# Sliding-window values as weights in two column halves, gates turned behind them, probabilities copied earlier in the tick

### Which function is being tuned?

```python
proj = hn @ w_in[layer]
(aq, ak, av, bq, bk, bv, iq, ik, iw, cq, gate) = jnp.split(proj, split_points, axis=-1)
oa = sliding_window_sink_attention(aq, ak, av, sinks[layer], rel_bias)   # heads of 64
ob = indexed_sparse_attention(bq, bk, bv, iq, ik, iw, rel_bias)          # 4 heads of 128
oc = memory_cross_attention(cq, mk, mv)                                  # 4 heads of 128
y = jnp.concatenate([oa, ob, oc], axis=-1) * jax.nn.silu(gate)
h = h + y @ w_out[layer]
...
# in sliding_window_sink_attention, for each of the 16 heads
p = jnp.exp(logits - m)
denom = jnp.sum(p, axis=-1, keepdims=True) + jnp.exp(sink - m)
probs = (p / denom).astype(v.dtype)
out = jnp.einsum('bcgrqk,bckgd->bcqgrd', probs, vb)
```

### What was edited?

The values are now the weights and the transposed probabilities are streamed: each matmul gives 64 rows of the transposed output, and the two heads of a pair write the two halves of the 128 partitions. Two pairs go together, in four goes. The gate, divided by the softmax sum, is made and transposed by itself (`y`, then `yaT`), and multiplied with the transposed output; its high and low parts come from that product in operations of 256 columns. ScalarE copies the probabilities to `PT` ahead of the high parts of the memory rows in the tick. Core of the diff:

```diff
-A_V_AT = [T_3B + 4 + 2 * j for j in range(PAIRS - 2)] + [T_MK + 1, T_MK + 5]
-A_Y_AT = [T_3B + 5 + 2 * j for j in range(PAIRS - 2)] + [T_MK + 3, T_MK + 7]
+GOES = PAIRS // 2
+A_G_AT = [T_3B + 4 + 4 * g for g in range(GOES - 1)] + [T_MK + 1]
+A_V_AT = [T_3B + 6 + 4 * g for g in range(GOES - 1)] + [T_MK + 4]
+A_P_AT = [t + 1 for t in A_V_AT]
+A_Y_AT = [t + 2 for t in A_V_AT]
...
+        yaT = at("yaT", [P, 2 * P], F32, X + 8 * KB)
...
 (ScalarE; the loop over pairs stood behind the memory rows' high parts)
+                for j in range(PAIRS):
+                    if n == A_T_AT[j]:
+                        act.wait_ge(s.a_turned, j + 1)
+                        if j >= 2:
+                            act.wait_ge(s.a_out, j // 2)
+                        act.activation(PT[:, j % 2, :], bank[6], ACT.Copy).then_inc(s.a_copied, 1)
+                for g in range(GOES):
+                    if n == A_V_AT[g]:
+                        act.wait_ge(s.g_turned, g + 1)
+                        if g >= 1:
+                            act.wait_ge(s.y_low, 2 * g)
+                        act.activation(yaT[:, :], bank[7][:, 256:512], ACT.Copy).then_inc(s.g_copied, 1)
+                    if n == A_Y_AT[g]:
+                        act.wait_ge(s.ya_made, g + 1)
+                        act.activation(yT_hi[0][:, 2 * g:2 * g + 2, :].rearrange("p a b -> p (a b)"), yaT[:, :], ACT.Copy)\
+                           .then_inc(s.y_high, 2)
                 if MEM_AT <= n < MEM_AT + 4:
...
 (VectorE)
-                for j in range(PAIRS):
-                    if n == A_Y_AT[j]:
-                        y_low(j, j + 1)
+                for g in range(GOES):
+                    if n == A_P_AT[g]:
+                        dve.wait_ge(s.g_copied, g + 1)
+                        dve.wait_ge(s.a_out, g + 1)
+                        dve.tensor_tensor(yaT[:, :], bank[7][:, 0:2 * P], yaT[:, :], ALU.mult).then_inc(s.ya_made, 1)
...
-                for j in range(PAIRS):
-                    if n == A_V_AT[j]:
-                        dve.wait_ge(s.a_probs, j + 1)
-                        dve.reciprocal(rec[:, 2 * j:2 * j + 2], den[:, 2 * j:2 * j + 2]).then_inc(s.a_rec, 1)
...
-                        dve.wait_ge(s.a_out, j + 1)
...
-                        for e in range(2):
-                            cols = slice(CHUNK * e, CHUNK * e + CHUNK)
-                            gated(j, cols, bank[7][:, cols], 2 * j + e, e == 1)
+                for g in range(GOES):
+                    if n == A_G_AT[g]:
+                        heads = slice(4 * g, 4 * g + 4)
+                        dve.wait_ge(s.a_probs, 2 * g + 2)
+                        dve.reciprocal(rec[:, heads], den[:, heads]).then_inc(s.a_rec, 1)
+                        if g == 0:
+                            dve.wait_ge(s.own_evac, 3)
+                        else:
+                            dve.wait_ge(s.g_turned, g)
+                        dve.wait_ge(s.a_rec, g + 1)
+                        carry()
+                        shares = rec[:, heads].rearrange("p (c o) -> p c o", o=1).to_broadcast([P, 4, CHUNK])
+                        dve.tensor_tensor(chunks(y[:, :, :].rearrange("p a b -> p (a b)"), 4), chunks(gsc[:, 2 * P * g:2 * P * g + 2 * P], 4),
+                                          shares, ALU.mult).then_inc(s.g_made, 1)
+                    if n == A_Y_AT[g]:
+                        dve.wait_ge(s.y_high, 2 * g + 2)
+                        parts = [t[0][:, 2 * g:2 * g + 2, :].rearrange("p a b -> p (a b)") for t in (yT_lo, yT_hi)]
+                        dve.tensor_tensor(parts[0], yaT[:, :], parts[1].bitcast(F32), ALU.subtract).then_inc(s.y_low, 2)
...
 (TensorE)
-                for j in range(PAIRS):
-                    if n == A_Y_AT[j]:
-                        y_turn(j)
...
-                for j in range(PAIRS):
-                    if n == A_V_AT[j]:
-                        pe.wait_ge(s.a_copied, j + 1)
-                        if j == 0:
+                for g in range(GOES):
+                    if n == A_V_AT[g]:
+                        pe.wait_ge(s.a_copied, 2 * g + 2)
+                        if g == 0:
                             pe.wait_ge(s.bqT_ready, 1)
                         else:
-                            pe.wait_ge(s.y_low, j)
-                        for e in range(2):
+                            pe.wait_ge(s.ya_made, g)
+                        values_of = slice(CHUNK * (g // 2), CHUNK * (g // 2) + CHUNK)
+                        for i in range(2):
                             for b in range(2):
-                                last = pe.matmul(bank[7][:, CHUNK * e:CHUNK * e + CHUNK], PT[:, j % 2, P * (2 * e + b):P * (2 * e + b) + P],
-                                                 av[:, b, CHUNK * (j // 4):CHUNK * (j // 4) + CHUNK], start=b == 0, stop=b == 1)
+                                for e in range(2):
+                                    last = pe.matmul(bank[7][CHUNK * e:CHUNK * e + CHUNK, P * i:P * i + P], av[:, b, values_of],
+                                                     PT[:, i, P * (2 * e + b):P * (2 * e + b) + P], start=b == 0, stop=b == 1)
                         last.then_inc(s.a_out, 1)
+                        pe.wait_ge(s.g_made, g + 1)
+                        turn(bank[7][:, 256:512], [y[:, i, :] for i in range(2)], s.g_turned)
...
-                        pe.wait_ge(s.y_low, PAIRS + h)
+                        if h == 0:
+                            pe.wait_ge(s.ya_made, GOES)
+                        else:
+                            pe.wait_ge(s.y_low, PAIRS + h)
```

More of the change, by code:

```diff
@@ L303, in __init__ @@
         self.a_rec = sem("a_rec")
+        self.g_made = sem("g_made")
+        self.g_turned = sem("g_turned")
+        self.g_copied = sem("g_copied")
+        self.ya_made = sem("ya_made")
         self.a_turned = sem("a_turned")
@@ L670, in y_high @@
             def y_high(m):
-                act.wait_ge(s.y_turned, m + 1)
+                act.wait_ge(s.y_turned, m - PAIRS + 1)
+                if m == PAIRS:
+                    act.wait_ge(s.y_low, PAIRS)
                 act.activation(yT_hi[m // 8][:, m % 8, :], bank[7][:, 256 + P * (m % 2):256 + P * (m % 2) + P], ACT.Copy)\
@@ L723, in _ @@
                     own_gate(3)
-                for j in range(PAIRS):
-                    if n == A_Y_AT[j]:
-                        y_high(j)
                 for h in range(BH):
@@ L878, in _ @@
                         act.wait_ge(s.c_turned, c + 1)
-                        act.wait_ge(s.a_out, PAIRS)
+                        act.wait_ge(s.a_out, GOES)
                         act.activation(PT[:, c, :], bank[6], ACT.Copy).then_inc(s.c_copied, 1)
@@ L1125, in y_free @@
             def y_free(m):
-                if m >= 2:
-                    dve.wait_ge(s.y_turned, m - 1)
+                if m < PAIRS + 2:
+                    dve.wait_ge(s.g_turned, GOES)
+                else:
+                    dve.wait_ge(s.y_turned, m - PAIRS - 1)
             def residual(i):
@@ L1190, in _ @@
                         y_low(13 + 2 * c, 14 + 2 * c)
-                for j in range(PAIRS):
-                    if n == A_V_AT[j]:
-                        dve.wait_ge(s.a_probs, j + 1)
-                        dve.reciprocal(rec[:, 2 * j:2 * j + 2], den[:, 2 * j:2 * j + 2]).then_inc(s.a_rec, 1)
-                        y_free(j)
-                        if j == 0:
+                for g in range(GOES):
[4 more added lines that the diff above has]
+                        if g == 0:
                             dve.wait_ge(s.own_evac, 3)
-                        dve.wait_ge(s.a_out, j + 1)
-                        dve.wait_ge(s.a_rec, j + 1)
+                        else:
+                            dve.wait_ge(s.g_turned, g)
+                        dve.wait_ge(s.a_rec, g + 1)
                         carry()
-                        for e in range(2):
-                            cols = slice(CHUNK * e, CHUNK * e + CHUNK)
-                            gated(j, cols, bank[7][:, cols], 2 * j + e, e == 1)
+                        shares = rec[:, heads].rearrange("p (c o) -> p c o", o=1).to_broadcast([P, 4, CHUNK])
[5 more added lines that the diff above has]
+                        dve.tensor_tensor(parts[0], yaT[:, :], parts[1].bitcast(F32), ALU.subtract).then_inc(s.y_low, 2)
                 for h in range(BH):
@@ L1489, in y_turn @@
             def y_turn(m, count=1):
-                pe.wait_ge(s.y_done, m + count)
+                pe.wait_ge(s.y_done, m - PAIRS + count)
                 for i in range(m, m + count):
```

### Where does the old version spend its time?

How to read it: one execution, slowest core, us unless ns; L and a number is a source line. 1 busy time by engine, 2 the same in 40 slices (tenths; PEclk the granted TensorE clock), 3 DMA queues, 4 the chain that set the end, 5 groups by cost and what they waited for, 6 DMA issues and landing times.

```text
span 452.3 us, 6341 instructions; the slowest of 8 cores (448.5 to 452.3 us)
## 1 busy us (share of the span) xinstructions
PE 438.7 (97%) x2258; PEld 370.7 (82%) x2258; DVE 338.9 (75%) x647; ACT 271.8 (60%) x412; POOL 86.3 (19%) x43
## 2 busy tenths in 40 slices
PE   6999999999999999999999999998999999999993
PEld 6888888888898888888888887787899988888872
DVE  2497756355289999999999987466977575588894
ACT  3657738345177666666676676557763544677882
POOL 0000000004304655566556521000000000000000
PEclk9899999999999999999999999999999999999998
DMA  6577864524068899999899867867069436999912
GB/s 152 164 245 233 247 164 150 188 74 136 13 191 274 276 319 325 320 270 298 274 290 325 270 185 182 224 172 237 0 203 295 134 93 188 297 343 342 338 73 93
DMA packets 36780, 97.24 MB, mean 215 GB/s; under 512 B 4556, under 2 KB 7372, under 8 KB 36748
## 3 DMA queue, kind: packets, MB, share of 16 engines
q1 hardware_dynamic: 32780, 89.88, 63.2%
q10 hardware_dynamic: 3968, 6.95, 6.0%
HBM read 94.97 MB, written 1.58 MB: 213 GB/s over the span
## 4 chain that ended last, share of the span: by engine, by line
PE 78%; DMA 7%; DVE 7%; ACT 3%; issue 3%; SPq 1%; POOL 1%; ACTq 0%; DVEq 0%; POOLq 0%
PE bank L1335 21%; PE bank L1337 20%; PE bank L1339 20%; DVE w_lo L965 4%; DMA w_raw<-w_stream 4%; PE bank L1395 3%; ACT w_hi L650 2%; PE bank L1486 2%; PE bank L1441 2%; PE bank L1442 2%; PE bank L1443 2%; PE bank L1534 2%; DMA w_raw_own<-w_stream 2%; DMA x_gained<-x_turned 2%; PE bank L1522 1%
## 5 line engine op out<-in xcount | busy, mean ns | idle before, releaser
L650 ACT ACTIVATE w_hi<-w_raw 128x512 fp32r<-128x512 f32 (+2 forms) x124 | 101.0, 821 | 58.7 <-PE bank L1339 31.1
L965 DVE TENSOR_TENSOR w_lo<-w_raw,w_hi 128x512 fp32r<-128x512 f32 (+2 forms) x102 | 91.5, 909 | 35.7 <-ACT w_hi L650 35.6
L1335 PE MATMUL bank<-w_hi,hn_hi 128*128 128x512 f32 (+2 forms) x304 | 104.9, 379 | 0.1
L1337 PE MATMUL bank<-w_lo,hn_hi 128*128 128x512 f32 (+2 forms) x304 | 102.9, 373 | 0.0
L1339 PE MATMUL bank<-w_hi,hn_lo 128*128 128x512 f32 (+2 forms) x304 | 102.9, 373 | 0.0
L1335 PEld LDWEIGHTS bank<-w_hi,hn_hi 128*128 128x128 f32 x304 | 57.1, 188 | 10.7 <-DVE w_lo L965 0.5
L1339 PEld LDWEIGHTS bank<-w_hi,hn_lo 128*128 128x128 f32 x304 | 57.1, 188 | 10.2
L1337 PEld LDWEIGHTS bank<-w_lo,hn_hi 128*128 128x128 f32 x304 | 57.2, 188 | 9.6
L610 POOL TENSOR_TENSOR w_lo<-w_raw,w_hi 128x1024 fp32r<-128x1024 f32 (+1 forms) x22 | 52.0, 2362 | 63.8 <-DVE w_lo L965 33.0
L1335 PE MATMUL bank<-hn_hi,w_hi 128*128 128x512 f32 x124 | 40.1, 396 | 2.9 <-DVE hn_lo L944 2.9
L1337 PE MATMUL bank<-hn_lo,w_hi 128*128 128x512 f32 x124 | 39.8, 394 | 0.0
(11 more groups left out here) (216 smaller groups left out, 736.4 us busy)
## 6 DMA issues: line engine op xcount, KB each, us to landing
w_raw<-w_stream SPq DMA_DIRECT2D x57, 512.0 KB, 6.0
w_raw<-w_stream SPq DMA_DIRECT2D x64, 256.0 KB, 4.9
x_gained<-x_turned SPq DMA_DIRECT2D x15, 512.0 KB, 7.2
w_raw_own<-w_stream SPq DMA_DIRECT2D x14, 512.0 KB, 5.7
w_raw_out<-w_stream SPq DMA_DIRECT2D x12, 512.0 KB, 7.4
w_raw_early<-w_stream SPq DMA_DIRECT2D x9, 512.0 KB, 6.9
w_raw_early<-w_stream SPq DMA_DIRECT2D x16, 256.0 KB, 5.7
w_raw_idx<-w_stream SPq DMA_DIRECT2D x5, 512.0 KB, 5.3
```

Of the source, the lines that this page charges most:

```text
L650: act.activation(w_hi[:, n % NW, 0:w], raw, ACT.Copy).then_inc(s.w_high, 1)
L965: dve.tensor_tensor(dst, raw, hi.bitcast(F32), ALU.subtract).then_inc(s.w_low_dve, 1)
L1335: pe.matmul(d, hi, r, start=start, stop=False, skip_group_check=mixed)
L1337: pe.matmul(d, hi, r, start=False, stop=False, skip_group_check=mixed)
```

### What were the times without the change?

| what | value |
|---|---|
| time, median of 3 runs | 471.96 us (470.42 to 495.57) |
| the profiled execution, own time | 454.06 us |
| its span, slowest core | 452.3 us (cores 448.5 to 452.3) |
| granted TensorE clock, mean of each core | 0.992 to 0.996 |
| busy: PE, PEld, DVE, ACT, POOL | 438.7, 370.7, 338.9, 271.8, 86.3 us |
| the chain that ended last | PE 78%, DMA 7%, DVE 7%, ACT 3%, issue 3% |
| HBM read | 94.97 MB, 213 GB/s over the span |

### Faster or slower?

Change in run time: -0.79%.

| | before | after |
|---|---|---|
| time, median of 9 runs | 456.19 us (452.67 to 495.57) | 451.07 us (449.50 to 452.49) |
| ratio after / before | | 0.9921, 95% interval 0.9903 to 0.9940 |
| profiled execution, own time | 454.06 us | 451.07 us |
| its span, slowest core | 452.3 us | 449.3 us |
| PE, DVE, ACT busy | 438.7, 338.9, 271.8 us | 436.5, 337.7, 272.2 us |

The kernel became 0.8% faster, about 3.6 us; the interval of the ratio makes that 2.7 to 4.4 us. Executions of about 470 us and more are left out of the ratio, since in those recorded core by core a die ran at a lower granted clock.

What follows compares the result with a forecast made beforehand. The prediction took TensorE to set the pace where the change acts. Value matmuls and waits summed to 1.3 + 2.5 = 3.8 us saved, giving 468.3 us, range 464.5 to 472.5.

Steps and rivals of the forecast that it cites:

- The level: Whole kernel's time after the change: predicted 468.3 us, range 464.5 to 472.5.
- The difference: Whole kernel: 1.3 us from value matmuls plus 2.5 us from waits, 3.8 us less, under one per cent.
- TensorE sets the pace in this stretch: Where the change acts, TensorE streams B values and memory rows almost without a gap, sliding heads' small matmuls between; no size.
- The value matmuls: Sliding heads' 64 value records, about 6.5 us before, take 5.2 us if column halves overlap as row halves do: gain 1.3 us.
- the price of one record: A value record alone, streaming 128 f32 columns, was taken to cost about 109 ns; without overlap 64 take 7.0 us.
- The allowance for overlap: Logits' row halves, twelve 256-column records in 0.98 us, 82 ns each instead of 109, applied to the values' column halves.
- The waits: TensorE's stops ahead of value matmuls (2.0 and 1.2 us) and output transposes (1.1 us): 2.5 of 4.3 us gained.
- The copies of the probabilities ahead of the memory rows: Copies ahead of the memory rows' high parts shorten TensorE's waits before value matmuls; part of the 2.5 us, no own size.
- Gates turned from a product two ticks old: Gate transposes use a product ready two ticks earlier, shortening TensorE's wait; part of the 2.5 us, no own size.
- The rival, 476 us: Column halves don't overlap, 0.5 us more; four goes' stops, 4 us more; slower by over 2% had chance 0.03.

### Why was the prediction wrong in level and in its terms, and near in the difference because two errors cancelled?

The measured outcome is 0.8% less time, ratio 0.9921 (0.9903 to 0.9940), 3.6 us at 455 us. **Main cause:** the value matmuls, which load weights of 64 columns instead of 128. TensorE paid 101 ns for each of the 64 records before and pays 64 ns after, 2.2 us less in all when the late start of each group is counted in. This was tested in the changed kernel with one head's matmuls placed behind the other's, where a group of 16 records and two transposes took 1.36 us. With 128 columns loaded instead of 64 and nothing else changed it took 1.92 us, the stretch from the query transposes to the memory keys grew from 57.2 to 59.0 us on every core, where the kernel before has 59.9, and the time went from 0.9946 to 0.9982 of the time before. The two intervals of time just overlap, so the stretch is the stronger evidence. A load of 128 columns also writes 128 output partitions instead of 64; no run parts the two.

Point by point:

- **The level.** This is the step that failed and put the result, 451.07 us, outside the range. The prediction took 3.8 us off 471.96 us and gave 468.3 us (the sum is 468.2), in a range of 464.5 to 472.5. The 471.96 us was the median of only three executions, all of them above 470 us (to 495.57 us); five of six later ones of the same kernel took 452.67 to 456.19 us, and the profiled one, at 454.06 us, had been in view. In the end the kernel before stood at a median of 456.19 us over nine executions.
- **The difference.** 3.8 us were forecast and 3.6 us measured, 0.8% both times. The direction was right; the size is luck: the value matmuls brought about 1.3 us more than forecast (2.2 and 0.4 us against 1.3), and the waits about 2.0 us less (0.9 us, of which 0.4 came back, against 2.5). These terms make 3.1 us. Between cores without the late weight tile before and without a stop ahead of the memory keys after, the way from the query transposes to the last memory-key matmul became 3.2 us shorter.
- **TensorE sets the pace in this stretch.** Right. The stretch from the query transposes to the memory keys went from 59.9 to 57.0 us, and nothing behind the memory keys moved.
- **The value matmuls: 1.3 us expected, through column halves overlapping as row halves do.** Wrong in the mechanism and too small. The term failed at the price of one record: 256 columns were read to cost 109 ns, and 128 f32 columns were taken for the same. In this kernel an f32 matmul leaves two records, and one record of 128 columns costs little more than a quarter of a 512-column one's 0.23 us, 57 ns. With the halves hardly alternating it cost 67 ns, and alternating brought only 3 ns more. The allowance for overlap was also read from the length of the logits' twelve records, 0.98 us; the next instruction starts 0.91 us after the first of them (302.10 to 303.01), 76 and not 82 ns a record. What had made the old record dear was its 128-column load, whether 64 or 128 columns were streamed behind it (0.81 us for eight either way). Counted from where the next projection matmul would have started, values took 8 x 0.82 = 6.6 us before and take 4 x 1.10 = 4.4 us after, 2.2 us less.
- **A term that the sum left out.** Behind each bundle of small matmuls the second projection matmul starts about 0.09 us later than usual (0.32 instead of 0.23 us behind the first). Eight value bundles became four, about 0.36 us. No run changed the number of bundles alone.
- **The waits: 2.5 of 4.3 us expected.** Too large. The 4.3 us were the slowest core's, and 1.6 us of its weight-load waiting and the 1.2 us of matmul waiting were one and the same stop, behind a weight tile that had come late on that core. One other core has such a stop there, of 0.63 us. Beside it all eight have two smaller ones, which the change removed: about 0.3 us ahead of the first values and 0.6 us ahead of the first gated product, 0.9 us. Part came back: 0.4 us for the last pair's softmax on every core, and 0.2 to 1.4 us ahead of the memory keys on four of the cores.
- **The copies of the probabilities ahead of the memory rows.** The prediction counted them into the gain. With this part alone the kernel before took 1.0007 (0.9971 to 1.0043) of its time: the stop moved from the values to the gated product. Taken out of the changed kernel, it left the way from the query transposes to the last memory-key matmul at 92.1 instead of 92.4 us. It is a trade, not a gain.
- **Gates turned from a product two ticks old.** Right that this frees TensorE, and worth more than it looked: with the gates turned one tick earlier, TensorE stood 3.9 us on one core for the product and 1.7 us for the copy of the turned gates, a wait that only this run has, and the kernel took 1.0072 of the time before.
- **The rival, 476 us, from halves that don't overlap and a stop of 1 us at each of the four groups.** Its first half came true without its price, as the records were cheap anyway; its second half did not come.

Two of these readings in the records of the slowest core of the kernel before (start, length, line, in brackets the idle time and its releaser). First the one stop that both a matmul's and its weight load's record show, then the projection matmul behind the logits' twelve records:

```profile
314.12 1.10 PE L1522 MATMUL bank<-av,PT 128*128 128x64 f32 x8 [1.16 <-ACT PT L869]
...
314.12 0.97 PEld L1522 LDWEIGHTS bank<-av,PT 128*128 128x128 f32 x8 [1.58 <-ACT PT L869]
```

```profile
302.10 0.98 PE L1598 MATMUL bank<-kz_split,w_lo 64*128 64x256 f32 x12
303.01 0.50 PE L1335 MATMUL bank<-w_hi,hn_hi 128*128 128x512 f32 x1
```

On the six cores without the late tile the terms of the stretch up to the memory keys, read from the distances between projection matmuls, add up: 1.6 us from six pairs' values in three groups (6 x 0.82 against 3 x 1.10), 0.3 us from three bundles fewer, 0.9 us of stops, 2.8 of the 2.9 us seen. What the whole kernel gained beyond that, 3.6 against 2.9 us, lies within the interval of the ratio (2.7 to 4.4 us), and no run takes it apart.

The Trainium skill's page "TensorE: Matmul & The Clock Gate", section "LDWEIGHTS (loading the stationary operand)", says that a weight load's time goes by its columns, P / 1.2 ns, whatever the contraction depth. An estimate from that figure is 107 ns for 128 columns and 53 ns for 64. The runs agree for the wide load: 101 to 111 ns a record with 128 columns loaded. With 64 the record sits at 64 to 67 ns, above both that estimate and the 57 ns that its 128 streamed columns take at the projection's rate.

The Trainium skill's page "TensorEngine Tiling (Array Packing)", section "Key Properties", says that different tiles can load and multiply in parallel. For column halves with f32 operands this case shows almost none of it: 1.02 us for 16 records with the halves alternating between matmuls, 1.07 us without. The measurement decides here.

### What carries over to other kernels?

When a small f32 matmul has one narrow and one wide operand, price both roles from rows of the trace. Here a record cost 101 ns with 128 columns loaded and 64 streamed, and 64 ns with the roles swapped, so the narrow operand belongs in the weights. Take waits from several cores before adding them up, and count a matmul's and its weight load's wait for one releaser once. Don't take the level from three executions that all lie 3.6% or more above the profiled one while the difference at stake is 1%. An operation moved ahead on a loaded engine is no gain until the one that it overtakes is shown to have slack.

### What did the runs show of the hardware that was not expected?

- With 128 f32 columns loaded, eight records cost 0.81 us both with 64 and with 128 columns streamed; 16 such records cost 1.78 us. With 64 columns loaded and 128 streamed, 16 cost 1.02 to 1.07 us.
- A record of an f32 matmul with 64 columns loaded and 128 streamed costs 64 ns, close to a quarter of the 0.23 us that a 512-column fp32r matmul takes, with two records for each f32 matmul.
- Column halves that alternate saved 0.05 us in 16 records.
- The first 64-column record starts about 0.09 us later behind the last projection matmul than a 128-column one does (284.58 to 284.90 us on core 4 of the changed kernel; 284.55 to 284.78 us on core 5 of the one with 128 columns loaded). The "Key Properties" of the Trainium skill's "TensorEngine Tiling (Array Packing)" say that a change of tiling mode drains TensorE, which would fit; no run here took it apart.
